# Two units of w_ff1 and of w_up made tile by tile with tokens on the partitions, and w_out of layer one too

## The edit

In layer one w_out runs tile 0 of both units and then tile 1 of both (`two_as_ready`), with the flips of the merged and of the scaled tokens cut in. In every layer the first two units after the norm (w_ff1, or two of w_up) are made by `two_by_tiles`: tile 0 of both, then tile 1 of both, tokens on the partitions. The sums are copied to `wide` and flipped back into banks by `columns_back`, where ScalarE and VectorE read them as they read the banks of `channels`. The second unit is flipped back after the third is made, so the hidden chunks come in the order 0, 2, 1, 3, .... High parts of the second units lie in spare room of `gates` and other buffers, and the steps of `ada` beside w_ff1 begin one unit later.

```diff
         spare_1 = slots(kvm_r, 0, PIECE) + slots(sm_r, PIECE) + slots(pT_r, 0)
+        spare_out = slots(gates_r, 0, 3 * PIECE) + slots(sm_r, PIECE) + slots(pT_r, 0)
+        spare_ff1 = slots(gates_r, PIECE, 2 * PIECE, 4 * PIECE, 5 * PIECE)
         spare_ff = slots(big_r, 0, PIECE, 2 * PIECE, 3 * PIECE)
+        spare_up = slots(gates_r, 2 * PIECE, 3 * PIECE, 4 * PIECE, 5 * PIECE)
         spare_down = slots(big_r, 0, PIECE, CH * S, CH * S + PIECE)
...
-        FF_STEPS = [[4, 2, 2, 2, 2, 2, 2, 0], [0] * 8]
-        FF_OUT = [{0: (0, 11), 1: (1, 0), 3: (1, 1), 5: (1, 2), 7: (1, 3)}, {0: (1, 11)}]
+        FF_STEPS = [[0, 4, 4, 2, 2, 2, 2, 0], [0] * 8]
+        FF_OUT = [{1: (0, 11), 2: (1, 0), 3: (1, 1), 5: (1, 2), 7: (1, 3)}, {1: (1, 11)}]
...
-                split(w_out[l], (512 * u, 512 * u + 512))
+                split(w_out[l], (512 * u, 512 * u + 512), spare=spare_out if u else None)
...
-                split(w_ff1[l], (512 * u, 512 * u + 512), beside=FF_STEPS[l][u - 1] if u else 0)
+                split(w_ff1[l], (512 * u, 512 * u + 512), beside=FF_STEPS[l][u - 1] if u else 0,
+                      spare=spare_ff1 if u == 1 else None)
...
-                split(w_up[l], (a0, a0 + 256), (b0, b0 + 256))
+                split(w_up[l], (a0, a0 + 256), (b0, b0 + 256), spare=spare_up if j == 1 else None)
...
-            def two_as_ready(second, flip_at):
+            def two_as_ready(flips, rings=(for_dve, outputs, for_dve, for_dve)):
 
                 units = [next_quarters() for _ in range(2)]
-                for t, u, r in ((0, 0, for_dve), (0, 1, outputs), (1, 0, for_dve), (1, 1, for_dve)):
+                for (t, u), r in zip(((0, 0), (0, 1), (1, 0), (1, 1)), rings):
                     get, n = units[u]
                     b, _n = claim(r)
                     for j in range(QUARTERS):
-                        if t == 0 and u == 1 and j == flip_at:
-                            flip_tile(second, 1)
+                        if (t, u, j) in flips:
+                            flip_tile(*flips[t, u, j])
                         w = get(j)
...
+            def columns_back(r, u):
+
+                for i in range(2):
+                    b, _n = claim(r)
+                    for f in range(2):
+                        for t in range(T):
+                            at = 512 * u + (2 * i + f) * P
+                            flip(b[:, f * S + t * P:f * S + (t + 1) * P], wide[:, t, at:at + P], r.full if f and t else None)
+
+            def two_by_tiles(r, flip_at):
+
+                units = [next_quarters() for _ in range(2)]
+                written = []
+                for t, u, own in ((0, 0, for_act), (0, 1, outputs), (1, 0, for_act), (1, 1, outputs)):
+                    get, n = units[u]
+                    b, at = claim(own)
+                    written.append(at)
+                    for j in range(QUARTERS):
+                        if (t, u, j) == (0, 1, flip_at):
+                            flip_tile(scaled, 1)
+                        if (t, u, j) == (1, 1, 2):
+                            pe.wait_ge(for_act.read, written[2])
+                            back_tile0.append(made[id(r)])
+                            columns_back(r, 0)
+                        w = get(j)
+                        for kk in range(2):
+                            c = 2 * j + kk
+                            features(c, [t])
+                            three(b[:, 0:n], feature_parts(c, slice(t * P, t * P + P)), (w[0][:, kk, :], w[1][:, kk, :]),
+                                  c == 0, c == KD - 1, own.full if c == KD - 1 else None)
+                        if t:
+                            owed.append((piece_used, 1))
+
+                def second_back():
+                    pe.wait_ge(outputs.read, written[3])
+                    columns_back(r, 1)
+
+                return second_back
...
-                tokens_as_ready(merged)
-                tokens_by_tiles(for_dve)
-                for t in range(T):
-                    flip_tile(scaled, t)
-                hid_tile0.append(made[id(for_act)])
-                for u in range(8):
-                    channels(for_act, False)
+                two_as_ready({(0, 0, 1): (merged, 1), (1, 1, 0): (scaled, 0)}, (outputs, for_dve, for_dve, outputs))
+                second_back = two_by_tiles(for_act, 0)
+                hid_tile0.append(back_tile0[-1])
+                for u in range(1, 8):
+                    if u > 1:
+                        channels(for_act, False)
+                    if u == 2:
+                        second_back()
                     if u in FF_OUT[l]:
                         modulation(FF_OUT[l][u][1])
                 linear_deep(FF_UNITS, scaled, 0 if l + 1 < LAYERS1 else 1)
...
-                flip_tile(scaled, 1)
-                conv_tile0.append(made[id(for_dve)])
-                for j in range(CH // 2):
+                second_back = two_by_tiles(for_dve, 2)
+                conv_tile0.append(back_tile0[-1])
+                for j in range(2, CH // 2):
                     channels(for_dve, True)
+                    if j == 2:
+                        second_back()
...
-                features_out(parts=True)
+                features_out(parts=True, tiles=[0])
+                highs(2)
+                features_out(parts=True, tiles=[1])
+                highs(2)
+                square_parts((0, 0), (0, 1))
                 highs(4)
+                seen.more(evac_dve)
+                features_out(mod[:, 24:32], mod[:, 16:24], True, [0])
+                square_parts((1, 0))
+                highs(3)
+                square_parts((1, 1))
+                tokens_back(0)
                 highs(1)
-                square_parts(*BY_HALVES)
-                highs(3)
-                seen.more(evac_dve)
-                features_out(mod[:, 24:32], mod[:, 16:24], True)
-                for u in range(16):
-                    b = tile()
-                    dst = hidT[:, 2 * u:2 * u + 2, :].rearrange("p c s -> p (c s)")
-                    link(act.activation(dst, b[:, :], ACT.Relu))
-                    read(act.activation(dst, dst, ACT.Square))
-                    if u % 2 == 0:
-                        highs(4)
+                features_out(mod[:, 24:32], mod[:, 16:24], True, [1])
+                highs(2)
+                tokens_back(1)
+                highs(2)
+                for u in HIDDEN_ORDER:
+                    for i in range(2):
+                        b = tile()
+                        dst = hidT[:, 4 * u + 2 * i:4 * u + 2 * i + 2, :].rearrange("p c s -> p (c s)")
+                        link(act.activation(dst, b[:, :], ACT.Relu))
+                        read(act.activation(dst, dst, ACT.Square))
+                        if u > 1 and i == 0:
+                            highs(4)
...
+            def tokens_back(t):
+
+                b = tile(outputs)
+                read(outputs, dve.tensor_copy(wide[:, t, 512:D], b[:, :]))
...
+                first_quarters(1)
                 features_out(parts=True, tiles=[1])
-
-                for k, (r, t, hf) in enumerate(((outputs, 0, 0), (for_dve, 1, 0), (for_dve, 0, 1), (for_dve, 1, 1))):
-                    gated(l, 0, k, r, t, hf)
-                    if k == 0:
-                        split_unit()
+                first_quarters(3)
+                gated(l, 0, 0, outputs, 0, 0)
+                gated(l, 0, 1, for_dve, 0, 1)
                 first_quarters(1)
-                scale_tokens()
+                scale_tokens([0])
                 first_quarters(1)
-                features_out(mod[:, 24:32], mod[:, 16:24], True)
+                gated(l, 0, 2, for_dve, 1, 0)
+                features_out(mod[:, 24:32], mod[:, 16:24], True, [0])
+                gated(l, 0, 3, outputs, 1, 1)
                 first_quarters(2)
+                scale_tokens([1])
+                first_quarters(4)
+                features_out(mod[:, 24:32], mod[:, 16:24], True, [1])
+                tokens_back(0)
 
                 def hidden(g):
 
-                    split_hidden(FF_UNITS, g, for_act.read, hid_tile0[l])
-
-                for u in range(8):
+                    split_hidden(FF_UNITS, g, for_act.read, hid_tile0[l], 6)
+
+                for u in range(1, 8):
                     if u == 7:
                         hidden(0)
                     split_unit(some_steps(FF_STEPS[l][u]))
+                    if u == 1:
+                        tokens_back(1)
...
                 products(0, 1)
+                first_quarters(1)
                 normed(1)
+                first_quarters(1)
                 scale_tokens([1])
+                first_quarters(2)
                 features_out(pcol[:, 2 + l, 96:104], None, True, [1])
+                tokens_back(0)
+                split_unit()
+                tokens_back(1)
...
```

More of the change, by code:

```diff
@@ L286, in two_blocks @@
         stick_tile0, conv_tile0 = [], []
+        back_tile0 = []
+        HIDDEN_ORDER = [0, 2, 1, *range(3, 8)]
```

(59 more changed lines are left out.)

## The program it belongs to

```python
# layers of the first block (w_out 1024x1024, w_ff1 1024x4096, w_ff2 4096x1024)
x = x + gate1[:, None, :] * (merged @ w_out[l])
hdn = modulate(rmsnorm(x, norm2_g[l]), shift2, scale2)
ff = jnp.square(jax.nn.relu(hdn @ w_ff1[l])) @ w_ff2[l]
x = x + gate2[:, None, :] * ff

# layers of the second block (w_up 1024x5632, w_down 2816x1024)
mix = hybrid_mixer(h, ..., w_out[l])                  # ends with mix @ w_out
x = x + rms_norm(mix, attn_post_norm[l])
h = rms_norm(x, ffn_pre_norm[l])
u = h @ w_up
c = conv_b + sum(u shifted by 2, 1, 0 tokens * conv_w[0..2])
a, b = jnp.split(c, 2, axis=-1)
x = x + rms_norm((silu(a) * b) @ w_down, ffn_post_norm[l])
```

## The kernel as it stood

| | |
|---|---|
| median of 3 runs | 1821.19 us (1816.86 to 1822.76) |
| the profiled execution | 1823.4 us, its span 1821.7 us |
| granted TensorE clock, mean | 0.979 |
| TensorE matmuls busy | 1719.5 us (94%), 9675 matmuls |
| VectorE busy | 1181.8 us (65%) |
| ScalarE busy | 833.7 us (46%) |
| DMA | 323.75 MB, 178 GB/s on average |

### Profiler output for the unedited kernel

How to read it: one execution, slowest core, us unless ns; L and a number is a source line. 1 busy time by engine, 2 the same in 40 slices (tenths; PEclk the granted TensorE clock), 3 DMA queues, 4 the chain that set the end, 5 groups by cost and what they waited for, 6 DMA issues and landing times. The chain is left out here.

```text
span 1821.7 us, 25496 instructions
## 1 busy us (share of the span) xinstructions
PE 1719.5 (94%) x9675; PEld 1432.4 (79%) x9675; DVE 1181.8 (65%) x2147; ACT 833.7 (46%) x1464; POOL 124.2 (7%) x272
## 2 busy tenths in 40 slices
PE   7899999989999999999899989998999999989998
PEld 7788676679987886774799878756998777659996
DVE  3886555766666975657545675744787766547885
ACT  2345364245443342651455444453554544635553
POOL 1000011000000000210000010130000100400000
PEclk9999999989999999999899999898999999989999
DMA  9687424647764984327455637504665466046652
GB/s 333 219 299 249 145 76 149 199 142 271 263 188 137 368 261 155 116 94 230 148 188 187 194 119 231 150 1 146 181 184 184 152 209 173 1 127 185 182 184 87
DMA packets 185914, 323.75 MB, mean 178 GB/s; under 512 B 13540, under 2 KB 101184, under 8 KB 185792
## 3 DMA queue, kind: packets, MB, share of 16 engines
q1 hardware_dynamic: 183200, 320.54, 54.5%
q10 hardware_dynamic: 2592, 1.57, 0.3%
HBM read 321.02 MB, written 1.05 MB: 177 GB/s over the span
## 5 line engine op out<-in xcount | busy, mean ns | idle before, releaser
L1624 DVE TENSOR_TENSOR ring_r<-ring,high 128x1024 fp32r<-128x1024 f32 (+3 forms) x406 | 481.0, 1198 | 306.0 <-ACT high L1245 297.1
L1245 ACT ACTIVATE high<-ring 128x1024 fp32r<-128x1024 f32 (+3 forms) x406 | 418.6, 1038 | 509.8 <-PE bank L679 396.4
L679 PE MATMUL bank<-featT_r,high 128*128 128x256 f32 x1216 | 349.9, 288 | 16.0 <-DVE oT_r L1656 14.4
L679 PE MATMUL bank<-oT_r,high 128*128 128x256 f32 x1216 | 347.7, 286 | 0.0
L679 PE MATMUL bank<-featT_r,ring_r 128*128 128x256 f32 x1216 | 347.5, 286 | 0.0
L679 PE MATMUL bank<-ring_r,featT_r 128*128 128x464 f32 (+3 forms) x736 | 281.2, 382 | 0.0
L679 PE MATMUL bank<-high,featT_r 128*128 128x512 f32 (+3 forms) x648 | 252.7, 390 | 3.9 <-DVE ring_r L1624 3.5
L679 PEld LDWEIGHTS bank<-featT_r,high 128*128 128x128 f32 x1216 | 237.3, 195 | 18.4 <-issue 16.3
L679 PE MATMUL bank<-high,oT_r 128*128 128x512 f32 (+3 forms) x648 | 246.7, 381 | 0.0
L679 PEld LDWEIGHTS bank<-oT_r,high 128*128 128x128 f32 x1216 | 237.4, 195 | 0.5 <-issue 0.5
L679 PEld LDWEIGHTS bank<-featT_r,ring_r 128*128 128x128 f32 x1216 | 237.2, 195 | 0.0
(11 more groups left out here) (247 smaller groups left out, 2087.5 us busy)
## 6 DMA issues: line engine op xcount, KB each, us to landing
ring<-in_w_ff SPq DMA_DIRECT2D x128, 512.0 KB, 4.4
ring<-in_w_ada SPq DMA_DIRECT2D x96, 512.0 KB, 5.7
ring<-in_w_up SPq DMA_DIRECT2D x176, 256.0 KB, 3.2
ring<-in_w_in SPq DMA_DIRECT2D x64, 464.0 KB, 5.1
ring<-in_w_in SPq DMA_DIRECT2D x48, 512.0 KB, 5.0
ring<-in_w_in SPq DMA_DIRECT2D x48, 474.0 KB, 4.8
ring<-in_w_down SPq DMA_DIRECT2D x44, 512.0 KB, 3.5
ring<-in_w_out SPq DMA_DIRECT2D x24, 512.0 KB, 5.0
```

Source lines behind the costliest of these rows:

```text
L679: ins = pe.matmul(o, a, b, start=start, stop=stop, skip_group_check=True)
L1245: act.activation(it["high"], it["raw"], ACT.Copy).then_inc(high_ready, 1)
L1624: dve.tensor_tensor(it["low"], it["raw"], it["high"].bitcast(F32), ALU.subtract).then_inc(low_ready, 1)
```

## Timing with the edit

Run time stayed within half a per cent, down by 0.46%.

The kernel after took 1812.0 us (median of 7 runs, 1806.98 to 1818.72) against 1822.04 us (7 runs) for the kernel before: a ratio of 0.9954, 95% interval 0.9934 to 0.9975. The medians differ by 10 us, and the ratio with its interval stands for 5 to 12 us, where 30 were forecast. 1812.0 us lies above the forecast range of 1778 to 1808 us.

A forecast was written before the change was run, and what follows sets the result against it. The prediction took TensorE to bound the kernel. At most some 44 us could be won, less 8 for flips back and 6 for waits left: 44 - 8 - 6 = 30, so 1821 - 30 = 1791 us, between 1778 and 1808 us.

The forecast's parts named there:

- The waits for the scaled tokens and the split features: TensorE's waits where a norm follows w_out: about 32 us in the four places, 6 us to be left.
- the slow start behind its pause: Matmuls after each pause at the norm run at a lowered clock: about 3 us a place, 12 in all.
- A unit with tokens on the partitions: In units after the norm: streams as many columns as before, so it costs TensorE the same.
- The 16 flips back: Flips added on TensorE in each place: about 2 us at the full clock, 8 us in all.
- the sum: Whole-kernel gain: 44 us at most, less 8 for flips back and 6 for waits left, makes 30 us.
- VectorE has more splits to do: Before the features of tile 1: 1.5 us of wait left in each place, 6 us in all.
- The strongest way to slower: After the norm, late pieces and VectorE's splits cost 13 us a place against 11: 1830 us; chance of slower 0.03.

## Looking back

### Why the forecast of 30 us came out at 10

The kernel became faster by 10 us (1822.04 to 1812.0, ratio 0.9954, interval 0.9934 to 0.9975). The forecast was 1791 us, between 1778 and 1808. A place is here the stretch around the norm behind w_out, one in each of the four layers. The gain was small since the pauses that it was to remove did go, and two thirds of what they gave were lost again in new pauses of TensorE. **The main cause is the ring of banks.** A unit of 512 columns, which keeps TensorE busy for 11.5 us when it is computed, is flipped back in 1.03 us, but takes two banks of a ring and as much time of their readers as a computed one. In the second block, with a ring of four banks, the next unit stood still for 6.04 us in each layer, until VectorE had read the unit before; in the first block, with a ring of two, the flips themselves stood still for 8.82 and 1.97 us. With these flips put into two banks of another ring, at the same place in the program, all four pauses vanished and the kernel took 1793.95 us, ratio to the kernel before 0.9863 (0.9846 to 0.9879). With the flips three units later in the second block the pause moved with them, 6.05 us at 1310.94 in place of 6.04 at 1284.96.

Step by step:

- *The waits for the scaled tokens and the split features would shrink from 32 us in the four places to 6.* Right, and better: from 32.5 to 0.7 us.
- *A place loses some 3 us more to the slow start behind its pause.* Right in size. In the second block before, the eight flips behind the first pause took 1.97 us, where eight take 1.03 us at the full clock. Behind the second pause, at 1255.83 us, matmuls of 256 columns started 0.21 us apart until about 1260.5 us and 0.12 us apart from then on, about 2 us more. The windows of the kernel before on the two sides of 1260.5 us show a granted clock of 0.50 and of 1.00, the low and the full level:

```profile
1256.10:1260.40 4.30, 4.30 (x21) 4.30 (x21) 0.18 (x1) 0.00 (x0) 0.00 (x0) 0.50 0.02 4
1260.70:1263.00 2.30, 2.30 (x21) 2.30 (x21) 0.70 (x1) 1.06 (x1) 0.00 (x0) 1.00 0.20 48
```

  The Trainium skill, "TensorE: Matmul & The Clock Gate", in "The HAM clock gate (the "warmup" mystery)", names two states, 1.2 GHz by default and 2.4 GHz once activity releases it. It gives N / 1.2 GHz from start to start in the first and N / 2.4 GHz + about 2.5 ns in the second, which makes, as estimates for 256 columns, 213 and 109 ns. The 0.21 us here agree with the first; the 0.12 us are more than the second, and the measured value is the one to use.

  But a part of this was not saved: behind the new pause of 6.04 us, 88 matmuls ran in 12 us at a granted clock of 0.86, and 103 in the next 12 us at 1.00.
- *A unit with tokens on the partitions costs TensorE the same.* Close: its matmuls of 512 columns started 0.2275 us apart, so 48 of them are 10.9 us, against 96 x 0.12 = 11.5. That is 0.6 us a unit in the change's favour.
- *The 16 flips back cost 2 us a place.* Right as TensorE time, two groups of eight of 1.03 us each. But this was the whole price that the sum gave them.
- *VectorE has more splits to do, so 1.5 us of wait are left in each place, 6 us in all.* This step failed. It counted the work of the readers ahead of the features, and the sum put at nothing the banks that the flips back take from the unit behind them. The new waits for a bank were 6.0 and 6.0 us in the second block and 8.8, 2.0 and 0.6 us in the first; with 2.1 us for split weights in the first layer they make 25.5 us, where 6 were forecast for all waits.
- *The strongest way to slower: the two units made tile by tile hold eight of the ten slots that weights stream through, so pieces land late.* It did not decide the sign, but it is real in one place of four. In the first layer ScalarE, between reading two banks, made four high parts and stood 8.0 us for the pieces of three of them. It was the pieces of w_ada, another weight streamed meanwhile, that made them late: four shared the slots with each w_ff1 unit there. With two in place of four beside the third and the fourth unit, the pause was 1.97 us, and the kernel took 1807.15 us (0.9927, 0.9912 to 0.9942). But late pieces need the two-bank ring to hurt this much: with the flips in other banks and the w_ada pieces as in the change, that layer's stretch, from the end of the product before w_out to the first matmul of w_ff2, took 129.4 us against 139.8.

With the bank pauses gone, the rest of the sum comes out: the four stretches from the product before the norm to the first matmul of w_ff2 or w_down took 543.4 us before and 513.7 with the flips in other banks, 29.7 us less, where 30 were forecast; the medians of the whole kernel differ by 26. That the numbers meet so closely is in part luck. The waits for split weights in the four places were 11 us, more than the 6 forecast for all waits, while eight cheaper units gave back 8 x 0.6 = 4.8 us that were not in the sum. Of the 10 us measured for the change itself the four stretches show 7.4. The rest lies outside them, 1.8 us of it ahead of the first place, where both programs do the same work, and is less than the spread of its runs. What part of the 29.7 us is due to running w_out tile by tile was not tried alone.

### What to carry to other kernels

A cheap producer needs as many buffers as a dear one. When a unit's result comes in a burst, count the free buffers of the ring at that moment and how long the readers take for the unit before; give the burst buffers of its own, or spread it. And when work is moved to cover a wait, look past the wait to the first point where the moved work comes back: here the cover was right, and the return trip cost two thirds of it.

### What was not expected of the hardware

- The clock fell behind short waits. With the flips in other banks, the only wait between 1271 and 1283 us was one of 2.92 us, and TensorE was busy without a gap from 1260 to 1272 us at a granted clock of 1.00. The granted clock of that window was 0.86: 64 matmuls in 9.08 busy us, where 0.119 us each would make 76. Between 1275.1 and 1280 us alone it was 0.65. In the kernel after the change the wait of 2.09 us at 393.33 us was followed by a granted clock of 0.62 between 393.4 and 396 us.

```profile
1271.00:1283.00 12.00, 9.08 (x64) 8.91 (x63) 11.06 (x18) 6.45 (x10) 0.00 (x0) 0.86 0.40 124
1283.00:1295.00 12.00, 12.00 (x102) 12.00 (x102) 8.88 (x13) 6.96 (x10) 0.00 (x0) 1.00 0.60 176
```

- At the full clock, replacing two matmuls of 256 moving columns by one of 512 saved 12 ns of start-to-start time (0.2275 against 2 x 0.12 us), 0.6 us for the 48 of a unit.
